# Overfull experts' further blocks between the 29th and the 30th expert, in a two-layer encoder kernel

## The chip, the cores and the metric

One core of a Trainium2 chip runs the whole kernel in one launch. The metric is device time in microseconds (us); lower is better. Engines are TensorE (PE), VectorE (DVE), ScalarE (ACT), GpSimd (POOL) and SyncE (SP). SP here does nothing but wait on semaphores and issue transfers.

## The reference, cut to what matters

Two layers over 256 tokens of width 1024, all in float32. The first half of a layer is attention; the second is a mixture of 32 experts. A token takes the best of 4 groups and in it the best 2 of 8 experts:

```
g_sel = argmax(t @ w_rg + b_rg)                  # one group of 4
top_v, top_i = top_k(e_logits[g_sel], 2)         # two of its 8 experts
hid = silu(xb @ w_gate[e]) * (xb @ w_up[e])      # (rows, 512)
y   = hid @ w_down[e]                            # (rows, 1024)
x   = x + sum over the two experts of weight * y
```

After the second layer the output is `rms_norm(x, norm_final)`; between the layers the next layer begins with `rms_norm(x, norm_mix)`. Which experts are crowded depends on the inputs alone.

## The kernel before, in words

**Experts.** The kernel reads each expert's three matrices once for each layer: gate, up and down, 2 MB each. It computes every expert for at most 32 tokens (`SLOTS`). Tokens are gathered by a matmul with a 0/1 matrix for four experts at a time (a quad, `gather(q)`), and after the quad its results are added into `x` by `combine(q)` on PE and four adds of 128x512 on DVE (`combined(q)`, line 1594). One expert on PE is `expert_up` (line 769), a transpose (line 974), and `expert_down` (line 777); ACT and DVE work between them and copy the result out (lines 1236 and 1634).

**Overfull experts.** Where an expert has more than 32 tokens, DVE lists the further blocks of 32 (`list_overs`): `over_n` holds how many, `over_e` which expert, `over_r` which block. Each engine loads `over_n` into a register and branches on it. An `over_round` gathers the block's tokens (line 989), does up, transpose and down, copies out (line 1254), multiplies by the weights (line 1008) and adds to `x` (line 1661). In the kernel before, this comes after all 32 experts and the last quad's combine; only then does DVE raise `x_final`, on which ACT waits before it squares the rows of `x` for the next norm (line 1038).

**Places for weights.** There are three: place 0 and place 1 are three slots each of a ring of six, place 2 (`LATE`) is a part of the tensor `late`. Expert e goes to place e % 3. SP issues all loads in one in-order queue (`expert`, lines 502 and 505): for expert e it waits until expert e-3 has done its up product, issues gate and up, waits until e-3 has done its down product and issues down. A further block's weights always go to place 2 (`over_weights`, line 565); before, place 2 is last used by expert 29 (counting from 0), so SP waits for expert 29's down product (line 569), then for the list, and issues them last of the layer. The next layer's projection weights (lines 525 and 526) go into `late` and into the ring, and SP waits for expert 30 and 31 to have left the ring's slots.

**Between the layers.** PE runs eight dummy matmuls (`keep_warm`, line 640), then waits for the normed rows `h` (line 1306) and transposes them (line 653). Before its last expert it also runs eight.

Of the kernel before, what the change touches and what calls it, by code (L numbers as in the profile page):

```python
# [25 lines left out]
ALU = mybir.AluOpType  # L26
# [3 lines left out]
P = 128  # L30
# [30 lines left out]

PLACES = 3
LATE = 2
TURNS_MIX = UNITS_MIX // RING
# [82 lines left out]
def build(nc, A, out):  # L147
    ds = bass.ds
    with ExitStack() as ctx:
# [185 lines left out]
        x_final = sem("x_final")  # L335
# [144 lines left out]
        def _(sp):  # L480
# [18 lines left out]
            def expert(l, e, i):  # L499

                if e % PLACES == LATE:
                    sp.dma_start(late_home(i), weights_of(l * E + e, i)).then_inc(late_in[i], 16)
                else:
                    s = 3 * (e % PLACES) + i
                    sp.dma_start(kw(s) if i == 2 else kn(s), weights_of(l * E + e, i)).then_inc(slot_in[s], 16)  # L505
# [6 lines left out]
            for l in range(DEPTH):  # L512
# [40 lines left out]

                for e in range(PLACES, E):
                    sp.wait_ge(gu_done, l * E + e - PLACES + 1)
                    expert(l, e, 0)
                    expert(l, e, 1)
                    sp.wait_ge(down_done, l * E + e - PLACES + 1)
# [8 lines left out]
                sp.wait_ge(down_done, l * E + E - PLACES + 1)  # L567
                sp.wait_ge(count_ready, l + 1)
                n = sp.value_load(over_n[0:1, 0:1], min_val=0, max_val=OVERS)
                with sp.If(n > 0):  # L570
                    over_weights(0)
                    sp.reg_add(over_sp, over_sp, 1)
                    with sp.If(n > 1):
                        with sp.Fori(1, OVERS) as item:
                            with sp.If(item < n):
                                sp.wait_ge(over_weights_used, sp.snap(over_sp))
                                over_weights(item)
                                sp.reg_add(over_sp, over_sp, 1)
# [56 lines left out]
        def _(pe):  # L635
# [147 lines left out]
            for l in range(DEPTH):  # L783
# [165 lines left out]
                gather(0)  # L949
                for e in range(E):  # L950
                    q, j = divmod(e, QUAD)
                    n = l * E + e
                    if e % PLACES == LATE:
                        gu, dn, arrives = late_gu, late_down, late_in
                        loaded = 16 * (l * TURNS_PLACE[LATE] + e // PLACES + 1)
                    else:
                        first = 3 * (e % PLACES)
                        gu, dn, arrives = ring[:, first:first + 2, :, :], kw(first + 2), slot_in[first:first + 3]
                        loaded = 16 * (l * TURNS_SLOT[first] + TURNS_MIX + e // PLACES + 1)
                    if j == 0:  # L960
                        pe.wait_ge(xg_act, l * QUADS + q + 1)
                    if e >= 2:
                        pe.wait_ge(ys_dve, n - 1)
                        pe.wait_ge(ys_act, n - 1)
                    if e == E - 1:
                        keep_warm(psS[:, 0, :], 8)
                    pe.wait_ge(arrives[0], loaded)
                    pe.wait_ge(arrives[1], loaded)
                    expert_up(lambda k: xg[q % 2][:, k, SLOTS * j:SLOTS * (j + 1)], gu, e % 2,
                              l * QUADS + q + 1 if j == 0 else None).then_inc(gu_done, 1)  # L970
                    if j == 0 and q:
                        combine(q - 1)
                    pe.wait_ge(hid_ready, n + 1)
                    pe.transpose(psO[:, 0, 0:P], hid[:, :], ident).then_inc(hidT_psum, 1)
                    pe.wait_ge(hidT_ready, n + 1)
                    pe.wait_ge(arrives[2], loaded)
                    expert_down(dn, e % 2).then_inc(down_done, 1)
                    if j == 2 and q + 1 < QUADS:
                        gather(q + 1)
                keep_warm(psS[:, 0, :], 2)  # L980
                combine(QUADS - 1)

# [31 lines left out]
                pe.wait_ge(count_ready, l + 1)  # L1014
                n_over = pe.value_load(over_n[0:1, 0:1], min_val=0, max_val=OVERS)
                with pe.If(n_over > 0):
                    pe.wait_ge(x_added, (l + 1) * ADDS_LAYER + X_LOADED)
                    pe.sem_inc(pe_marks, 1)
                    over_round()
                    with pe.If(n_over > 1):  # L1020
                        with pe.Fori(1, OVERS) as item:
                            with pe.If(item < n_over):
                                over_round()
                            with pe.Else():
                                pe.nop()
                    with pe.Else():
                        pe.nop()
                    pe.nop()
                with pe.Else():
                    pe.nop()  # L1030
# [3 lines left out]
        def _(act):  # L1034
# [42 lines left out]
            for l in range(DEPTH):  # L1077
# [148 lines left out]
                gathered(0)  # L1226
                for e in range(E):
                    q, j = divmod(e, QUAD)
                    n = l * E + e
                    act.wait_ge(gu_done, n + 1)  # L1230
                    act.activation(sg[:, :], psT[:, e % 2, 0:P], ACT.Silu).then_inc(sg_ready, 1)  # L1231
                    act.wait_ge(hidT_psum, n + 1)
                    act.activation(hidT[:, :], psO[:, 0, 0:P], ACT.Copy).then_inc(hidT_ready, 1)  # L1233
                    act.wait_ge(down_done, n + 1)
                    for g in range(2):
                        m = act.activation(ys[SLOTS * j:SLOTS * (j + 1), g * S:(g + 1) * S],  # L1236
                                           psT[SLOTS * g:SLOTS * (g + 1), e % 2, S:2 * S], ACT.Copy)
                    m.then_inc(ys_act, 1)
                    if j == 2 and q + 1 < QUADS:
                        gathered(q + 1)  # L1240

# [17 lines left out]
                act.wait_ge(count_ready, l + 1)  # L1259
                n_over = act.value_load(over_n[0:1, 0:1], min_val=0, max_val=OVERS)  # L1260
                with act.If(n_over > 0):
                    over_round()
                    with act.If(n_over > 1):
                        with act.Fori(1, OVERS) as item:
                            with act.If(item < n_over):
                                over_round()
                            with act.Else():
                                act.nop()
                    with act.Else():
                        act.nop()  # L1270
                    act.nop()
                with act.Else():
                    act.nop()

                act.activation(warm[:, :], eps_c[:, :], ACT.Sqrt)
                act.wait_ge(x_final, l + 1)
# [5 lines left out]
        def _(dve):  # L1282
# [84 lines left out]
            for l in range(DEPTH):  # L1367
# [251 lines left out]
                select(0)  # L1619
                dve.wait_ge(rank_psum, l * 2 + 2)  # L1620
                dve.tensor_copy(counts, psO[0:1, 1, S:S + E]).then_inc(counts_read, 1)
                gathered(0)
                select(1)
                list_overs()
                for e in range(E):
                    q, j = divmod(e, QUAD)
                    n = l * E + e
                    dve.wait_ge(sg_ready, n + 1)
                    dve.tensor_tensor(hid[:, :], sg[:, :], psT[:, e % 2, P:2 * P], ALU.mult).then_inc(hid_ready, 1)  # L1629
                    if j == 0 and q:  # L1630
                        combined(q - 1)
                    dve.wait_ge(down_done, n + 1)
                    for g in (2, 3):
                        m = dve.tensor_copy(ys[SLOTS * j:SLOTS * (j + 1), g * S:(g + 1) * S],  # L1634
                                            psT[SLOTS * g:SLOTS * (g + 1), e % 2, S:2 * S])
                    m.then_inc(ys_dve, 1)
                    if j == 2 and q + 1 < QUADS:
                        gathered(q + 1)
                        if q + 2 < QUADS:
                            select(q + 2)  # L1640
                combined(QUADS - 1)

# [23 lines left out]
                dve.wait_ge(x_added, (l + 1) * ADDS_LAYER + X_LOADED)  # L1666
                dve.wait_ge(count_ready, l + 1)
                n_over = dve.value_load(over_n[0:1, 0:1], min_val=0, max_val=OVERS)
                with dve.If(n_over > 0):
                    over_round(0)  # L1670
                    with dve.If(n_over > 1):
# [35 lines left out]
```

## Time and profile before

| | |
|---|---|
| median of 3 runs | 1357.44 us (1351.29 to 1360.57) |
| the profiled execution: its time | 1355.59 us |
| the profiled execution: its span | 1353.8 us |
| mean granted TensorE clock | 0.882 of full speed |
| busy: PE / DVE / ACT | 74% / 32% / 25% of the span |
| moved by DMA | 473.47 MB, mean 350 GB/s |

The span runs from the first to the last instruction; the time of the execution is 1.8 us longer. Times in the trace count from the span's start. Layer 0's experts run from about 210 to 663 us and layer 1's from about 865 to 1318 us, with a round for one further block behind them.

### The profile page before, as it was taken

Reading aid. Unit: us, or ns where it says so; the run is one execution under the profiler, and the core shown is the slowest. Engines: PE = TensorE matmul, PEld = TensorE weight load, DVE = VectorE, ACT = ScalarE, POOL = GpSimd, SP = SyncE. Lnnn points to the kernel's source line nnn. Section 1 sums busy time; section 2 is a strip of 40 time slices with the busy share of each in tenths; the row PEclk is TensorE's granted clock in tenths of the full one; section 3 lists DMA queues with packets and bytes.
Section 4 is the critical chain, followed back from the end, with each engine's and each line's share of the span. In section 5 each row is a group of like instructions: output and inputs, shape, how many; then the busy total and the mean of one; then the engine's idle time right before and its main releaser. Section 6 shows DMA issues by size and latency. Waiting matters only on the chain.

```text
span 1353.8 us, 22163 instructions
## 1 busy us (share of the span) xinstructions
PE 997.0 (74%) x9815; PEld 698.3 (52%) x9815; DVE 430.3 (32%) x855; ACT 334.2 (25%) x758; POOL 12.0 (1%) x24
## 2 busy tenths in 40 slices
PE   7999998756665755566799999876665666666565
PEld 6998885333333433233599889644332434334233
DVE  4587763211111111101357867521111111110111
ACT  4477542110111101010345863311010101101002
POOL 2000000000000000000000000000000000000000
PEclk9999999888878878787999999998787878888786
DMA  9944287999999999999993354799999999999991
GB/s 335 372 153 157 109 319 304 422 416 424 420 422 418 422 423 419 420 422 421 384 343 125 125 203 187 284 419 421 422 423 417 422 421 422 418 422 422 421 418 73
DMA packets 81152, 473.47 MB, mean 350 GB/s; under 512 B 3985, under 2 KB 6126, under 8 KB 64414
## 3 DMA queue, kind: packets, MB, share of 16 engines
q1 hardware_dynamic: 79472, 466.45, 85.0%
q0 software_dynamic: 1488, 5.48, 1.3%
q8 instruction: 81, 1.33, 0.4%
q14 instruction: 17, 0.14, 0.0%
q10 hardware_dynamic: 94, 0.07, 0.0%
HBM read 470.91 MB, written 1.07 MB: 349 GB/s over the span
## 4 chain that ended last, share of the span: by engine, by line
DMA 43%; PE 35%; SPq 11%; DVE 4%; ACT 4%; issue 1%; DVEq 0%; ACTq 0%
DMA ring<-in_w_exp_up_dram 42%; SPq L505 11%; PE psT L769 9%; PE psA L679 3%; PE psA L680 3%; PE psA L681 3%; PE psT L777 2%; PE psS L921 1%; PE psA L854 1%; ACT h L1055 1%; PE psA L855 1%; PE psA L856 1%; PE psS L718 1%; ACT gate_hi_r L1105 1%; DMA late<-in_w_in_dram 1%
## 5 line engine op out<-in xcount | busy, mean ns | idle before, releaser
L1629 DVE TENSOR_TENSOR late<-moe,psT 128x128 f32<-128x128 f32 x64 | 18.4, 288 | 532.1 <-ACT moe L1231 532.1
L769 PE MATMUL psT<-ring,late 128*32 128x256 f32 x1408 | 108.7, 476 | 88.1 <-DMA ring<-in_w_exp_up_dram 88.1
L769 PE MATMUL psT<-ring,hT 128*32 128x256 f32 x1408 | 105.3, 465 | 74.1 <-DMA ring<-in_w_exp_up_dram 74.1
L1231 ACT ACTIVATE moe<-psT 128x128 f32<-128x128 f32 x64 | 17.8, 278 | 534.1 <-PE psT L769 534.1
L769 PEld LDWEIGHTS psT<-ring,late 128*32 128x32 f32 x1408 | 60.9, 136 | 134.5 <-issue 122.2
L681 PE MATMUL psA<-hT_hi_r,ring_r 128*128 128x256 f32 x448 | 126.7, 283 | 0.0
L769 PEld LDWEIGHTS psT<-ring,hT 128*32 128x32 f32 x1408 | 58.8, 133 | 117.9 <-issue 103.0
L1634 DVE COPY hT<-psT 32x256 f32<-32x256 f32 x128 | 54.3, 424 | 166.3 <-PE psT L777 165.5
L777 PE MATMUL psT<-ring,late 128*32 128x256 f32 x1408 | 86.3, 386 | 17.3 <-ACT late L1233 16.0
L769 PE MATMUL psT<-late 128*32 128x256 f32 x640 | 57.4, 536 | 49.8 <-DMA late<-in_w_exp_up_dram 49.8
L681 PEld LDWEIGHTS psA<-hT_hi_r,ring_r 128*128 128x128 f32 x448 | 86.0, 192 | 0.0
L1236 ACT ACTIVATE hT<-psT 32x256 f32<-32x256 f32 x128 | 47.8, 373 | 135.5 <-PE psT L777 134.8
L769 PE MATMUL psT<-late,hT 128*32 128x256 f32 x640 | 51.0, 488 | 38.7 <-DMA late<-in_w_exp_up_dram 38.7
L679 PE MATMUL psA<-hT_hi_r,gate_hi_r 128*128 128x256 f32 x256 | 75.8, 296 | 2.5 <-DVE ring_r L1388 1.1
L680 PE MATMUL psA<-hT_r,gate_hi_r 128*128 128x256 f32 x256 | 72.7, 284 | 0.0
L769 PEld LDWEIGHTS psT<-late 128*32 128x32 f32 x640 | 30.2, 152 | 76.9 <-issue 74.3
L777 PEld LDWEIGHTS psT<-ring,late 128*32 128x32 f32 x1408 | 43.0, 110 | 51.1 <-ACT late L1233 29.2
L921 PE MATMUL psS<-moe,h 128*128 128x128 f32 x512 | 63.0, 283 | 3.0 <-DVE moe L1572 3.0
L921 PEld LDWEIGHTS psS<-moe,h 128*128 128x128 f32 x512 | 60.0, 196 | 9.5 <-issue 9.5
L769 PEld LDWEIGHTS psT<-late,hT 128*32 128x32 f32 x640 | 27.7, 140 | 61.1 <-issue 55.0
L679 PE MATMUL psA<-hT_hi_r,w_hi_r 128*128 128x256 f32 x208 | 59.1, 284 | 0.0
L680 PE MATMUL psA<-hT_r,w_hi_r 128*128 128x256 f32 x208 | 58.9, 283 | 0.0
(328 smaller groups left out, 1642.4 us busy)
## 6 DMA issues: line engine op xcount, KB each, us to landing
ring<-in_w_exp_gate_dram SPq DMA_DIRECT2D x44, 2048.0 KB, 34.3
ring<-in_w_exp_up_dram SPq DMA_DIRECT2D x44, 2048.0 KB, 30.7
ring<-in_w_exp_down_dram SPq DMA_DIRECT2D x44, 2048.0 KB, 34.5
late<-in_w_exp_up_dram SPq DMA_DIRECT2D x21, 2048.0 KB, 30.8
late<-in_w_exp_gate_dram SPq DMA_DIRECT2D x21, 2048.0 KB, 33.7
late<-in_w_exp_down_dram SPq DMA_DIRECT2D x21, 2048.0 KB, 34.6
ring<-in_w_in_dram SPq DMA_DIRECT2D x16, 2048.0 KB, 23.5
ring<-in_w_out_dram SPq DMA_DIRECT2D x4, 2048.0 KB, 8.4
```

Of the source, the lines that this page charges most:

```text
L505: sp.dma_start(kw(s) if i == 2 else kn(s), weights_of(l * E + e, i)).then_inc(slot_in[s], 16)
L679: pe.matmul(psA[:, n % 2, 0:S], hi[:, k, :], h_hi[:, k, :], start=(k == 0), stop=False)
L680: pe.matmul(psA[:, n % 2, 0:S], hi[:, k, :], h_lo[:, k, :], start=False, stop=False)
L681: i = pe.matmul(psA[:, n % 2, 0:S], lo[:, k, :], h_hi[:, k, :], start=False, stop=(k == KD - 1))
L718: m = pe.matmul(psS[:, c, t * S:(t + 1) * S], qm[:, t * P:(t + 1) * P], km, start=True, stop=True)
L769: m = pe.matmul(psT[SLOTS * g:SLOTS * (g + 1), b, 0:2 * P], x_cols(k), gu[:, :, k, g * P:(g + 1) * P], start=(k == 0), stop=(k == KD - 1))
L777: m = pe.matmul(psT[SLOTS * g:SLOTS * (g + 1), b, S:2 * S], hidT[:, SLOTS * j:SLOTS * (j + 1)], dn[:, j, g * S:(g + 1) * S], start=(j == 0 ...
L921: m = pe.matmul(psS[:, k // 4, k % 4 * P:(k % 4 + 1) * P], h[:, t, k * P:(k + 1) * P], sel[:, t, :, :].rearrange("p e s -> p (e s)"), star ...
L1231: act.activation(sg[:, :], psT[:, e % 2, 0:P], ACT.Silu).then_inc(sg_ready, 1)
L1236: m = act.activation(ys[SLOTS * j:SLOTS * (j + 1), g * S:(g + 1) * S], psT[SLOTS * g:SLOTS * (g + 1), e % 2, S:2 * S], ACT.Copy)
L1629: dve.tensor_tensor(hid[:, :], sg[:, :], psT[:, e % 2, P:2 * P], ALU.mult).then_inc(hid_ready, 1)
L1634: m = dve.tensor_copy(ys[SLOTS * j:SLOTS * (j + 1), g * S:(g + 1) * S], psT[SLOTS * g:SLOTS * (g + 1), e % 2, S:2 * S])
```

## The change

The expert loop's 30th expert (index 29, `LISTED`) gets the whole of `over_n` rounds in front of it on each engine. The places change for the last three: experts 29 and 30 take places 0 and 1, which experts 27 and 28 leave, and expert 31 takes place 2. SP issues, after expert 28's weights: the first further block's weights into place 2 once expert 26 has left it (if there is a block), then experts 29 and 30, then any other further blocks, then waits (if there was a block) until the last round has done with its weights, and issues expert 31. The two groups of waits for the next layer's weights count one expert less. The semaphore `x_final` is gone: the rounds end before the last quad's combine. The round itself is not changed.

```
 PLACES = 3
 LATE = 2
+LISTED = E - 3
+def place_of(e):
+    return e % PLACES if e < LISTED else e - LISTED
...
                     elif l:
                         if u % 3 == 2:
-                            sp.wait_ge(down_done, l * E - 1 + u // 3)
+                            sp.wait_ge(down_done, l * E - 2 + u // 3)
                         else:
-                            sp.wait_ge(gu_done, l * E - 1 + u // 3)
+                            sp.wait_ge(gu_done, l * E - 2 + u // 3)
...
+                def next_turn(e, before):
+                    sp.wait_ge(gu_done, l * E + before + 1)
                     expert(l, e, 0)
                     expert(l, e, 1)
+                    sp.wait_ge(down_done, l * E + before + 1)
                     expert(l, e, 2)
...
+                for e in range(PLACES, LISTED):
+                    next_turn(e, e - PLACES)
+                sp.wait_ge(down_done, l * E + LISTED - PLACES + 1)
                 sp.wait_ge(count_ready, l + 1)
                 n = sp.value_load(over_n[0:1, 0:1], min_val=0, max_val=OVERS)
                 with sp.If(n > 0):
                     over_weights(0)
...
+                next_turn(LISTED, LISTED - 2)
+                next_turn(LISTED + 1, LISTED - 1)
+                with sp.If(n > 0):
                     with sp.If(n > 1):
...
+                    sp.wait_ge(over_weights_used, sp.snap(over_sp))
+                    sp.sem_inc(sp_marks, 1)
...
+                for i in range(3):
+                    expert(l, E - 1, i)
```

On PE, with the same on ACT and DVE (there with `x_added` for the 7th quad ahead of the list, and without the two last waits):

```
+                def listed_rounds():
+                    pe.wait_ge(count_ready, l + 1)
+                    n_over = pe.value_load(over_n[0:1, 0:1], min_val=0, max_val=OVERS)
+                    with pe.If(n_over > 0):
+                        pe.wait_ge(x_added, l * ADDS_LAYER + (QUADS - 1) * (2 * TT) + (ADDS_MIX + X_LOADED))
+                        pe.wait_ge(wT_ready, l * QUADS + QUADS)
+                        pe.wait_ge(ys_dve, l * E + LISTED)
+                        pe.wait_ge(ys_act, l * E + LISTED)
+                        over_round()
...
                     if e >= 2:
                         pe.wait_ge(ys_dve, n - 1)
                         pe.wait_ge(ys_act, n - 1)
+                    if e == LISTED:
+                        listed_rounds()
                     if e == E - 1:
                         keep_warm(psS[:, 0, :], 8)
...
                 act.activation(warm[:, :], eps_c[:, :], ACT.Sqrt)
-                act.wait_ge(x_final, l + 1)
...
-                dve.sem_inc(x_final, 1)
                 norm_rows(l + 1)
```

## Rows read from the trace of the kernel before

**Rows 1.** The page: the span, and the DMA engines' busy tenths in 40 slices.
```profile
span 1353.8 us, 22163 instructions
...
DMA  9944287999999999999993354799999999999991
```
**Rows 2.** The tile late on SP's queue, by line: count, ns min/median/max, first and last start.
```profile
L565 SPq DMA_DIRECT2D late<-in_w_exp_gate_dram x1: 3266/3266/3266, 1287.1 to 1287.1; - x1
```
**Rows 3.** The chain that ended last, in order of time: start us, us, what.
```profile
1265.85 7.99 SPq L505
1273.89 31.74 DMA ring<-in_w_exp_up_dram
1305.76 3.69 PE psT L769 x64
```
**Rows 4.** SP's queue, the further block's down matrix: issue, and landing with that before it.
```profile
1291.73 1.52 SPq L565 DMA_DIRECT2D late<-in_w_exp_down_dram  x1
...
DMA to landing us min/median/max: 29.5/31.9/34.2
```
**Rows 5.** Timeline of layer 1's end: start us, us, what, [idle before <-releaser].
```profile
1271.91 0.85 DVE L1634 COPY hT<-psT 32x256 f32<-32x256 f32 x2 [1.75 <-PE psT L777]
...
1276.11 6.19 PE L769 MATMUL psT<-late 128*32 128x256 f32 x64 [4.27 <-DMA late<-in_w_exp_up_dram]
...
1299.79 3.72 PE L640 MATMUL psS<-tab 128*128 128x256 f32 x16
...
1310.88 1.93 PE L777 MATMUL psT<-ring,late 128*32 128x256 f32 x32 [0.41 <-ACT late L1233]
...
1317.59 0.69 DVE L1594 TENSOR_TENSOR x<-x,psS 128x512 f32<-128x512 f32 x1 [0.17 <-PE psS L946]
1320.56 0.40 DVE L1650 TENSOR_SCALAR kdup<-tab,rank 128x32 f32 x2 [2.28 <-issue]
...
1321.42 6.32 PE L989 MATMUL psS<-kdup,h 128*128 128x32 f32 x32 [3.87 <-DVE kdup L1652]
...
1337.77 1.54 ACT L1254 ACTIVATE gain_ffn<-psT 32x256 f32<-32x256 f32 x4 [2.05 <-PE psT L777]
...
1343.79 0.69 DVE L1661 TENSOR_TENSOR x<-x,psA 128x512 f32<-128x512 f32 x1 [0.62 <-PE psA L1008]
1345.04 1.06 ACT L1038 ACTIVATE hT<-x 128x1024 f32<-128x1024 f32 x1 [4.22 <-DVEq L1682]
...
1346.83 1.28 DVE L1306 SCALAR_TENSOR_TENSOR h<-x,rs,gain_mix 128x1024 f32<-128x1024 f32 x1
...
1348.23 1.28 DVE L1306 SCALAR_TENSOR_TENSOR h<-x,rs,gain_mix 128x1024 f32<-128x1024 f32 x1
```
**Rows 6.** Timeline of layer 0's end and layer 1's beginning.
```profile
660.93 0.69 DVE L1594 TENSOR_TENSOR x<-x,psA 128x512 f32<-128x512 f32 x1 [0.17 <-PE psA L946]
...
662.65 0.69 DVE L1594 TENSOR_TENSOR x<-x,psS 128x512 f32<-128x512 f32 x1 [0.17 <-PE psS L946]
664.55 1.06 ACT L1038 ACTIVATE hT<-x 128x1024 f32<-128x1024 f32 x1 [3.90 <-DVEq L1682]
...
666.20 5.41 PE L640 MATMUL psO<-tab 128*128 128x256 f32 x16 [3.59 <-issue]
...
671.45 1.04 PE L653 MATMUL psT<-tab,h 128*128 128x128 f32 x8
...
675.31 1.06 ACT L1087 ACTIVATE w_hi_r<-ring 128x1024 fp32r<-128x1024 f32 x1
```
**Rows 7.** Line 526 on SP's queue, the first projection block of layer 1: issue and landing.
```profile
L526 SPq DMA_DIRECT2D ring<-in_w_in_dram x1: 12082/12082/12082, 641.3 to 641.3; - x1
...
DMA to landing us min/median/max: 24.5/24.5/24.5
```
**Rows 8.** Timeline of PE where two experts' weights are there already, layer 0.
```profile
224.56 1.93 PE L777 MATMUL psT<-ring,late 128*32 128x256 f32 x32 [0.37 <-ACT late L1233]
...
231.36 1.93 PE L777 MATMUL psT<-late 128*32 128x256 f32 x32 [0.37 <-ACT late L1233]
```

More of the change, by code:

```diff
@@ L947, in combine @@
                                       ys[:, half * 512:(half + 1) * 512], start=True, stop=True).then_inc(comb_done, 1)
[L949 to L981, printed above, removed]
                 def over_round():
@@ L1026, in _ @@
                     with pe.Else():
                         pe.nop()
-                    pe.nop()
-                with pe.Else():
-                    pe.nop()
+                gather(0)
+                for e in range(E):
+                    q, j = divmod(e, QUAD)
+                    n = l * E + e
+                    if place_of(e) == LATE:
+                        gu, dn, arrives = late_gu, late_down, late_in
+                        loaded = 16 * (l * TURNS_PLACE[LATE] + turn_of(e) + 1)
+                    else:
+                        first = 3 * place_of(e)
+                        gu, dn, arrives = ring[:, first:first + 2, :, :], kw(first + 2), slot_in[first:first + 3]
+                        loaded = 16 * (l * TURNS_SLOT[first] + TURNS_MIX + turn_of(e) + 1)
+                    if j == 0:
+                        pe.wait_ge(xg_act, l * QUADS + q + 1)
+                    if e >= 2:
+                        pe.wait_ge(ys_dve, n - 1)
+                        pe.wait_ge(ys_act, n - 1)
+                    if e == LISTED:
+                        listed_rounds()
+                    if e == E - 1:
+                        keep_warm(psS[:, 0, :], 8)
+                    pe.wait_ge(arrives[0], loaded)
+                    pe.wait_ge(arrives[1], loaded)
+                    expert_up(lambda k: xg[q % 2][:, k, SLOTS * j:SLOTS * (j + 1)], gu, e % 2,
+                              l * QUADS + q + 1 if j == 0 else None).then_inc(gu_done, 1)
+                    if j == 0 and q:
+                        combine(q - 1)
+                    pe.wait_ge(hid_ready, n + 1)
+                    pe.transpose(psO[:, 0, 0:P], hid[:, :], ident).then_inc(hidT_psum, 1)
+                    pe.wait_ge(hidT_ready, n + 1)
+                    pe.wait_ge(arrives[2], loaded)
+                    expert_down(dn, e % 2).then_inc(down_done, 1)
+                    if j == 2 and q + 1 < QUADS:
+                        gather(q + 1)
@@ L1033, in _ @@
+                keep_warm(psS[:, 0, :], 2)
+                combine(QUADS - 1)
         @block.scalar
@@ L1257, in over_round, with listed_rounds @@
                     act.nop()
[L1259 to L1268, printed above, removed]
+                def listed_rounds():
+                    act.wait_ge(count_ready, l + 1)
+                    n_over = act.value_load(over_n[0:1, 0:1], min_val=0, max_val=OVERS)
+                    with act.If(n_over > 0):
+                        over_round()
+                        with act.If(n_over > 1):
+                            with act.Fori(1, OVERS) as item:
+                                with act.If(item < n_over):
+                                    over_round()
+                                with act.Else():
+                                    act.nop()
+                        with act.Else():
+                            act.nop()
+                        act.nop()
@@ L1269, in _ @@
                     with act.Else():
                         act.nop()
-                    act.nop()
-                with act.Else():
-                    act.nop()
+                gathered(0)
+                for e in range(E):
+                    q, j = divmod(e, QUAD)
+                    n = l * E + e
+                    if e == LISTED:
+                        listed_rounds()
+                    act.wait_ge(gu_done, n + 1)
+                    act.activation(sg[:, :], psT[:, e % 2, 0:P], ACT.Silu).then_inc(sg_ready, 1)
+                    act.wait_ge(hidT_psum, n + 1)
+                    act.activation(hidT[:, :], psO[:, 0, 0:P], ACT.Copy).then_inc(hidT_ready, 1)
+                    act.wait_ge(down_done, n + 1)
+                    for g in range(2):
+                        m = act.activation(ys[SLOTS * j:SLOTS * (j + 1), g * S:(g + 1) * S],
+                                           psT[SLOTS * g:SLOTS * (g + 1), e % 2, S:2 * S], ACT.Copy)
+                    m.then_inc(ys_act, 1)
+                    if j == 2 and q + 1 < QUADS:
+                        gathered(q + 1)
@@ L1677, in _ @@
                     with dve.Else():
                         dve.nop()
-                    dve.nop()
-                with dve.Else():
-                    dve.nop()
-                dve.sem_inc(x_final, 1)
+                select(0)
+                dve.wait_ge(rank_psum, l * 2 + 2)
+                dve.tensor_copy(counts, psO[0:1, 1, S:S + E]).then_inc(counts_read, 1)
+                gathered(0)
+                select(1)
+                list_overs()
+                for e in range(E):
+                    q, j = divmod(e, QUAD)
+                    n = l * E + e
+                    if e == LISTED:
+                        listed_rounds()
+                    dve.wait_ge(sg_ready, n + 1)
+                    dve.tensor_tensor(hid[:, :], sg[:, :], psT[:, e % 2, P:2 * P], ALU.mult).then_inc(hid_ready, 1)
+                    if j == 0 and q:
+                        combined(q - 1)
+                    dve.wait_ge(down_done, n + 1)
+                    for g in (2, 3):
+                        m = dve.tensor_copy(ys[SLOTS * j:SLOTS * (j + 1), g * S:(g + 1) * S],
+                                            psT[SLOTS * g:SLOTS * (g + 1), e % 2, S:2 * S])
+                    m.then_inc(ys_dve, 1)
+                    if j == 2 and q + 1 < QUADS:
+                        gathered(q + 1)
+                        if q + 2 < QUADS:
+                            select(q + 2)
@@ L1683, in _ @@
+                combined(QUADS - 1)
                 norm_rows(l + 1)
```

102 lines of the change are left out of this document (32 added, 70 removed).

## The prediction

> **What bounds the kernel now.** I read the page first. The DMA line is at 9 through two long stretches, with gaps where attention runs [rows 1]: each layer's 32 experts are a stream of weights, and PE waits for it. The chain of waits says the same at one expert's size. SP is released by expert 28's up product, is 8.0 us in an issue, the next up matrix lands 31.7 us after that, and PE starts at once [rows 3]. That up product is expert 31's. Expert 29's began at 1276.11 after 4.27 us of idling for DMA [rows 5], so two experts take 1305.76 - 1276.11 = 29.65 us, 14.8 each. Within the stream nothing on PE, ACT or DVE costs anything; a place's release counts only if the stream would otherwise run dry.
>
> The second view is who issued what into `late`. The further block's weights were issued once, at 1287.1, in layer 1 [rows 2]; layer 0 has none, since line 565 has no second start. So the change has two unequal parts: in layer 1 a real round moves, in layer 0 only the question whether there is one.
>
> The third view is the timeline behind each layer's last expert, where no stream covers anything.
>
> **Layer 1: what is on the path now.** The last weights are the round's down matrix, issued at 1291.73 and landed 34.2 us later (the higher figure; 29.5 is the up matrix), at 1325.9 [rows 4]. Expert 31 is finished before that: down product at 1310.88, last add at 1317.59 + 0.69 = 1318.28. DVE needs 2.28 us for its registers and branch, PE starts the gather at 1321.42, and the last add of the round ends at 1343.79 + 0.69 = 1344.48 [rows 5]. Gather to last add is thus 23.1 us, and nothing in it waits for a weight: the up product began 7.6 us behind the gather's start, at 1329, after all had landed.
>
> **Layer 1: with the change.** The bytes are the same and come in the order 28, the block, 29, 30, 31, so the last to land is expert 31's down matrix at about 1325.9, its up matrix at 1305.6 + 14.8 = 1320.4. The release of the last place is now the round itself, so it has to be placed in time. DVE copies expert 28 out until 1271.91 + 0.85 = 1272.76 [rows 5]; plus 2.28 for registers and 0.86 for the 0/1 matrices, the gather starts at 1275.9, level with PE's own 3.87 us of branching. The block's weights take the stream's slot behind 28, landing 1276.1 + 5 = 1281; its up product needs them at 1275.9 + 7.6 = 1283.5: not late. The round's results are copied out (1337.77 + 1.54 - 1321.42 = 17.9 us behind the gather's start) at 1293.8, and there SP issues expert 31. At that time experts 29's down and 30 are still to come, until about 1276.1 + 5 + 29.65 = 1310.8. So **the queue holds about 15 us of work** when the last issue joins it: no gap. The round ends on PE at 1275.9 + 23.1 = 1299. Experts 29 and 30 landed meanwhile or do so by 1310.8. With weights there, PE needs 231.36 - 224.56 = 6.8 us for one [rows 8]: 29 is done by 1306, 30 by about 1314, the eight dummies take 3.72 [rows 5] and PE is ready at 1318, before 1320.4.
>
> Then expert 31 is the end: down product at 1325.9, and from there as now, 1318.28 - 1310.88 = 7.4 us to the last add: 1333.3. **Against 1344.48 that is 11.2 us less.**
>
> **The norm behind it.** ACT now waits for `x_final` and squares both rows after the last add: 1345.04 - 1344.48 = 0.56, then 1.79 to the first normed row (1346.83), and the second ends at 1348.23 + 1.28, in all 5.0 us after the last add [rows 5]. With the semaphore gone, ACT squares row 0 when the second of the four adds is done, 1.7 us before the last. Only row 1 is left: some 0.1 + 1.79 + 1.28 = 3.2 us. Gain 1.8. The switch of ACT's table is hidden behind the combine before and after.
>
> **Layer 0.** There is no round, but the questions stand in the tail. The last add ends at 662.65 + 0.69 = 663.34, ACT squares at 664.55 (1.21 later), and PE idles 3.59 us, "issue", before its eight dummies, which then take 5.41 us instead of 3.72; the first transposes start at 671.2, though by the steps above the first normed row was there at 664.55 + 1.79 + 1.28 = 667.6 [rows 6, 5]. So PE's branch sets the end of this layer. Moved, the dummies follow the combine at 662.6 and end at 666.3. Row 0 of `x` is complete at 660.93 + 0.69 = 661.6, so its norm is ready behind DVE's last add: 663.34 + 0.3 + 1.28 = 665.0, and row 1's at 666.5. The transposes start at 666.3: **4.9 us less**. If the dummies keep their 5.41 us they start at 668.0, 3.2 less; that is the lower end. What could be late next is weights: the first projection block was issued at 641.3 and landed 24.5 later, 665.8 [rows 7], while ACT reads it at 675.31 [rows 6], 670.4 with the change. Covered by 4.6 us. All later loads are released by PE's progress and move with it.
>
> **What is moved costs nothing, and its cover.** The questions (3.6 us on PE, 2.3 on DVE [rows 5, 6]) now stand before expert 29, where PE idles 4.27 us and DVE longer. Expert 29 is issued when 27's up product is done instead of 26's. That is one expert of lead less (14.8 of the present 8.0 + 31.7 = 39.7 us [rows 3]), and SP has expert 28's matrices still in the stream then. Without that cover each us of lateness would be one of time. The queue is shorter than now for the last three experts, never empty.
>
> The Trainium skill, "Runtime: NRT & Kernel Launch", section "Instruction fetch mechanics", says that a taken branch outside the fetched window stalls the engine until a DMA has brought its target. By that rule the move sets such fetches in the middle of the busiest stretch, on SP too, and gives back time in both layers' tails; the idle time marked "issue" in layer 0 agrees with it.
>
> **Sum.** 11.2 + 1.8 + 4.9 = 17.9 us from 1355.59 us, the profiled execution's own time (span 1353.8 plus 1.8): 1337.7. The median of the runs shown is 1.85 higher, so 1339.6. Bounds: the layer 0 part is 3.2 to 4.9; the layer 1 part is 11.2 if PE is ready at 1320.4, and up to 5 less otherwise (below). Its upper end is 12: the last matrix landed 5.5 us behind expert 31's up matrix as placed above, and in mid-stream a matrix takes 14.8 / 3 = 4.9.
>
> **Rivals.**
> *PE catches up too slowly (1 in 10).* After idling, PE needed 6.19 us for an up product that takes 3.69 warm [rows 3, 5]. If 29 and 30 run so, each takes 9.3 and the dummies 5.4: 1299 + 18.6 + 5.4 = 1323, and expert 31's down product comes at 1328 to 1331, 2 to 5 us later. Against: PE is busy for 23 us of the round just before. Time 1342 to 1345.
>
> *Layer 0's part doesn't pass through (1 in 12).* Attention in layer 1 is a chain of PE, ACT and DVE; a lower granted clock, or projections landing after the bias transfer, could absorb 4.9. For: DMA is full there too. Against: no wait for DMA stands behind the transposes, and the margin is 4.6. Time 1344.5.
>
> *Slower: the stream runs dry (1 in 20).* SP is in order, and expert 31's matrices, the final norm's gains and in layer 0 the next projections stand behind its waits and branches. Each us by which the block's weights are used up after about 1310.8 is a us of empty queue and a us of time; I place it at 1293.8. It decides against the change only from 1310.8 + 17.9, some 35 us late, or if SP's branches under a full queue stop it for over 15 us before expert 29 in both layers. Such a case gives 1360 to 1375. No engine's branch in these rows is longer than PE's 3.87 us [rows 5].
>
> *Branches cost more in mid-stream, by the page's rule (1 in 20).* If each of PE's and SP's jumps costs twice the 3.6 us, the round ends some 7 us later, at 1306, and PE reaches expert 31 at 1325 instead of 1320.4: 5 us lost, 1344.5, and still faster.
>
> **Numbers.** My case has the remaining 0.72: 1339.6, alone 1335 to 1344. The first, second and fourth rival lie at 1342 to 1345; the slower one is left out. Range 1333 to 1348, which takes in the runs' own spread about the median. About 1% (13.6 us) is what a measurement of this kernel can tell from no change. Faster by more: nearly all of my case and half of the three rivals near the line, 0.81; within: 0.14; slower: 0.05.
>
> **What would show it.** Right: line 565's issues near 1245, the gather near 1276 (all minus 5), DMA full until some 1320, expert 31's down product the last and its last add 7.4 us later, one row squared before the last add, PE's dummies in layer 0 straight behind the combine. Wrong: a dip of DMA between the round's end and expert 31's landing, PE reaching expert 31 with weights already there, or transposes in layer 1 at the old distance from the last add.

## The result, and the profile after

The changed kernel takes 1338.77 us (median of 4 runs, 1337.19 to 1340.32), beside 1355.68 us for the kernel before (4 runs). The ratio is 0.9874, with a 95% interval of 0.9836 to 0.9912: faster, by 16.9 us. A later set gave 0.9861 (0.9837 to 0.9886).

The two profiled executions have spans of 1353.8 and 1336.9 us, again 16.9 apart, so the traces can account for the whole. The end of layer 1, in the timeline (start us, us, what, idle before and releaser):

```profile
1267.30 0.86 DVE L1710 COPY hT<-psT 32x256 f32<-32x256 f32 x2 [1.75 <-PE psT L800]
...
1270.48 7.03 PE L978 MATMUL psS<-kdup,h 128*128 128x32 f32 x32 [3.25 <-DVE kdup L1660]
...
1289.69 6.82 PE L997 MATMUL psA<-gain_ffn,wv 32*128 32x512 f32 x8 [1.75 <-ACT gain_ffn L1267]
...
1290.28 0.43 SPq L513 DMA_DIRECT2D late<-in_w_exp_up_dram  x1
...
1296.55 0.69 DVE L1669 TENSOR_TENSOR x<-x,psA 128x512 f32<-128x512 f32 x1 [1.02 <-PE psA L997]
1298.25 6.32 PE L792 MATMUL psT<-ring,late 128*32 128x256 f32 x64 [1.74 <-issue]
...
1307.73 3.64 PE L792 MATMUL psT<-ring,late 128*32 128x256 f32 x64
...
1314.65 3.72 PE L663 MATMUL psS<-tab 128*128 128x256 f32 x16
...
1318.30 3.66 PE L792 MATMUL psT<-late 128*32 128x256 f32 x64
...
1323.38 1.93 PE L800 MATMUL psT<-late 128*32 128x256 f32 x32 [0.37 <-ACT late L1299]
...
1329.10 1.06 ACT L1067 ACTIVATE hT<-x 128x1024 f32<-128x1024 f32 x1 [1.45 <-DVE x L1626]
...
1330.10 0.69 DVE L1626 TENSOR_TENSOR x<-x,psS 128x512 f32<-128x512 f32 x1 [0.17 <-PE psS L969]
```

The round (gather at line 978, its last add at 1296.55) now stands between experts 28 and 29, three experts (line 792, the up products) follow, the last of them behind eight dummies (line 663, listed as x16), and the layer ends with expert 31's down product and its own last add at 1330.79. In [rows 5] the layer ended with the round's add at 1344.48. ACT squares row 0 at 1329.10, before the last add. SP issues expert 31 at 1290, inside the round. The two of its matrices that matter land like this (SP's queue, line 513, the window of the down matrix's issue at 1290.75: the up matrix 26.6 us after its issue at 1290.28, the down matrix 31.1 us after its own):

```profile
DMA to landing us min/median/max: 26.6/28.8/31.1
```

So up lands at 1316.9 and down at 1321.9, and yet PE begins the up product at 1318.3, right behind its dummies, without idling: **PE is late by 1.4 us.** From the round's gather on it never waits for DMA before that.

The end of layer 0, which answers to [rows 6]:

```profile
661.84 3.62 PE L663 MATMUL psO<-tab 128*128 128x256 f32 x16
...
662.04 0.69 DVE L1626 TENSOR_TENSOR x<-x,psS 128x512 f32<-128x512 f32 x1 [0.17 <-PE psS L969]
...
662.84 1.28 DVE L1338 SCALAR_TENSOR_TENSOR h<-x,rs,gain_mix 128x1024 f32<-128x1024 f32 x1
...
665.29 1.04 PE L676 MATMUL psT<-tab,h 128*128 128x128 f32 x8
```

The dummies follow the combine at once, and the transposes start 665.29 - 662.04 = 3.25 us behind the last add's start; in [rows 6] it was 671.45 - 662.65 = 8.80.

**Ledger of the 16.9 us**, each as a distance before minus the same distance after:

| stretch | us gained |
|---|---|
| start to layer 0's last add (662.65; 662.04) | 0.6 |
| last add to the first transposes of layer 1 (8.80; 3.25) | 5.5 |
| transposes to expert 28 of layer 1 (1260.17 - 671.45; 1255.83 - 665.29) | -1.8 |
| expert 28's up product to the layer's last add (84.3; 75.0) | 9.3 |
| last add to the second normed row (5.0; 3.0) | 2.0 |
| normed row to the end (4.3; 3.1) | 1.2 |

The third line is mostly one matmul group: layer 1's first gather took 5.26 us in this execution and 3.81 in the one before, though nothing in it changed. The fourth line rests on one profiled execution of each kernel; how far it varies comes up with the prediction below.

### The profile page after: what moved, and what is told of

Same layout as the page of the kernel before. It is cut to its first block, busy times and chain, and to the rows that moved or that the text cites. A ratio compares the mean times of both kernels' runs of the same rounds, so it can differ in the third digit from the quotient of the medians.

```text
span 1336.9 us, 22165 instructions
## 1 busy us (share of the span) xinstructions
PE 989.3 (74%) x9815; PEld 693.1 (52%) x9815; DVE 429.9 (32%) x855; ACT 334.2 (25%) x758; POOL 11.5 (1%) x24
## 4 chain that ended last, share of the span: by engine, by line
DMA 43%; PE 36%; SPq 10%; DVE 4%; ACT 4%; issue 1%; DVEq 0%; ACTq 0%
DMA ring<-in_w_exp_up_dram 40%; SPq L516 10%; PE psT L792 10%; PE psA L702 3%; PE psA L703 3%; PE psA L704 3%; DMA late<-in_w_exp_up_dram 2%; PE psT L800 2%; DMA ring<-in_w_in_dram 1%; PE psA L877 1%; ACT h L1084 1%; PE psA L878 1%; PE psA L879 1%; PE psS L944 1%; PE psS L741 1%
## 5 line engine op out<-in xcount | busy, mean ns | idle before, releaser
L792 PE MATMUL psT<-ring,late 128*32 128x256 f32 x1408 | 111.0, 482 | 88.7 <-DMA ring<-in_w_exp_up_dram 80.7
L800 PE MATMUL psT<-ring,late 128*32 128x256 f32 x1408 | 86.7, 387 | 17.3 <-ACT late L1299 15.9
L792 PE MATMUL psT<-late 128*32 128x256 f32 x640 | 52.0, 496 | 42.7 <-DMA late<-in_w_exp_up_dram 42.7
L792 PE MATMUL psT<-late,hT 128*32 128x256 f32 x640 | 47.1, 459 | 39.8 <-DMA late<-in_w_exp_up_dram 39.8
```

The lines of the kernel that those rows point to most:

```text
L792: m = pe.matmul(psT[SLOTS * g:SLOTS * (g + 1), b, 0:2 * P], x_cols(k), gu[:, :, k, g * P:(g + 1) * P], start=(k == 0), stop=(k == KD - 1))
L800: m = pe.matmul(psT[SLOTS * g:SLOTS * (g + 1), b, S:2 * S], hidT[:, SLOTS * j:SLOTS * (j + 1)], dn[:, j, g * S:(g + 1) * S], start=(j == 0 ...
```

## The experiments

The theory: PE's question held layer 1's start; the squares under the adds are worth their length; the round now costs only its bytes; the stream has spare work when expert 31 is issued. The rivals: `x_final` or the order of the places made the gain of layer 0; the round on PE is still on the path; the lead of the issue matters by itself. Medians within one set ran on one chip, beside its own runs of the kernel before: 1355.17 us in the first set, 1356.29 in the second, 1355.59 in the third.

**PE asks once more behind the last combine (first set).**

```
                 combine(QUADS - 1)
+                pe.wait_ge(count_ready, l + 1)
+                n_over = pe.value_load(over_n[0:1, 0:1], min_val=0, max_val=OVERS)
+                with pe.If(n_over > OVERS - 1):
+                    over_round()
...
```

> The changed kernel, in which PE alone loads over_n once more after the last quad's combine and branches over a body that is never taken. Theory (PE's question in the tail of layer 0 is what held layer 1's transposes back): PE idles some 3.5 us again before its eight dummies, these run at a lower clock, and the first transposes of layer 1 stand 9 us instead of 3.2 us behind the start of the last add of layer 0 (665.3 - 662.0 now, 671.2 - 662.65 in the kernel before); 5 to 6 us slower than the changed kernel, and nothing in layer 1, where PE has no work behind its last combine. Rival (ACT's late squares, through x_final, held layer 1 back): under 1 us slower.

1343.85 us, ratio 0.9918 (0.9903 to 0.9932); the changed kernel had 1338.77 and 1336.11 in its two sets. The timeline of layer 0's end:

```profile
661.14 0.69 DVE L1641 TENSOR_TENSOR x<-x,psS 128x512 f32<-128x512 f32 x1 [0.17 <-PE psS L969]
...
665.02 5.41 PE L663 MATMUL psO<-tab 128*128 128x256 f32 x16 [3.92 <-issue]
670.27 1.04 PE L676 MATMUL psT<-tab,h 128*128 128x128 f32 x8
```

PE idles 3.92 us, the dummies are back at 5.41 us, and the transposes stand 9.1 us behind the last add's start. One question on one engine gives back 5.9 us there, the whole gain of layer 0. The rival, that ACT's late squares held layer 1 back, falls.

**ACT squares late (first set).**

```
                 act.activation(warm[:, :], eps_c[:, :], ACT.Sqrt)
+                act.wait_ge(x_added, (l + 1) * ADDS_LAYER + X_LOADED)
```

> The changed kernel, in which ACT waits for the last add of the last quad before it squares either row, as x_final made it do. Theory (row 0's square under the last two adds is worth its own length): in layer 1 the second normed row ends some 4.7 to 5 us behind the last add instead of 3.0, 1.7 to 2 us of time; in layer 0 the first normed row moves from 1.5 to 3.3 us behind the last add, past PE's dummies, so 1 to 1.5 us more there. In all 2.7 to 3.5 us slower than the changed kernel. Rival (layer 0 is held by the dummies alone): 1.7 to 2 us in all.

1338.00 us, ratio 0.9872 (0.9857 to 0.9887): no slower than the changed kernel's 1338.77, where 2.7 to 3.5 us more were expected. The trace does show the cost where it was looked for, though smaller:

```profile
1327.56 0.69 DVE L1627 TENSOR_TENSOR x<-x,psS 128x512 f32<-128x512 f32 x1 [0.17 <-PE psS L969]
1328.28 1.06 ACT L1067 ACTIVATE hT<-x 128x1024 f32<-128x1024 f32 x1 [3.17 <-DVE x L1627]
...
1331.45 1.28 DVE L1339 SCALAR_TENSOR_TENSOR h<-x,rs,gain_mix 128x1024 f32<-128x1024 f32 x1
```

The second row ends 1332.73 - 1328.25 = 4.5 us behind the last add instead of 3.0, so 1.5 us in layer 1; in layer 0 the transposes start 3.8 us behind the last add's start (665.26 - 661.42) instead of 3.25, 0.6 us. Those 2.1 us are lost in the 2 to 3 us by which executions of one kernel differ elsewhere: here expert 29's up product took 4.94 us, in the changed kernel's two profiles 6.32 and 6.54. The early square is shown in the timeline, not in the time.

**The kernel before without the question in layer 0 (second set).** On SP, PE, ACT and DVE:

```
+                if l:
                     pe.wait_ge(count_ready, l + 1)
...
```

> The kernel before, in which no engine asks for further blocks in layer 0 (its list is empty on these inputs); x_final is still raised and waited for, and layer 1 is as it was. Theory: the dummies of PE follow the last combine at once and end about 3 us behind the last add; the first normed row, squared late, is ready 3.3 us behind it, so layer 1's transposes start some 4.5 us earlier than in the kernel before: 4 to 5 us faster. Rival (the gain of layer 0 came from issuing and placing the last experts otherwise): no faster.

1350.78 us, ratio 0.9960 (0.9942 to 0.9978), 5.5 us faster. The distance from last add to transposes is 662.78 - 659.53 = 3.25, as in the changed kernel:

```profile
659.53 0.69 DVE L1597 TENSOR_TENSOR x<-x,psS 128x512 f32<-128x512 f32 x1 [0.17 <-PE psS L947]
659.59 1.06 ACT L1040 ACTIVATE hT<-x 128x1024 f32<-128x1024 f32 x1 [2.52 <-DVEq L1686]
```

ACT squares row 0 at 659.59, before the last add has ended: with the question, DVE's own wait for the last add left layer 0 too, so `x_final` came as soon as the adds were issued. The experiment is therefore the whole of layer 0's tail, not the question with `x_final` kept; the late squares alone were worth 0.6 us of this distance in the experiment before, and the other 0.4 or so between the expected 4.5 and the 5.5 stays open. With the first experiment it brackets layer 0's part: 5.5 us taken from the old kernel, 5.9 given back by the new.

**The round left out of both kernels (second set).**

```
-                    st.then(dve.tensor_scalar(item_is, items, 0.0, None, ALU.is_gt))
+                    st.then(dve.tensor_scalar(item_is, items, 1e6, None, ALU.is_gt))
```

> The kernel before with its list emptied, so that the further block in layer 1 is left out (its tokens' share is missing from the output): 6.3 MB less, and no round. Theory: expert 31's last add ends the layer as it did at 1318.3, the norm follows: 26 us faster than the kernel before, all of it round, since the block's weights landed beside it.

> The changed kernel with its list emptied, so that the further block in layer 1 is left out (its tokens' share is missing from the output). Theory (in the changed kernel the block costs the stream its 6.3 MB, 14.8 us at 422 GB/s, and at most 2 us more through PE's lateness): 15 to 17 us faster than the changed kernel, and 6 to 9 us faster than the kernel before with its list emptied (both layers' tails). Rival (the round's 23 us on PE are still on the path): 20 us or more faster than the changed kernel.

The kernel before: 1326.46 us, ratio 0.9781 (0.9755 to 0.9808), 29.8 us faster. The changed kernel: 1321.45 us, ratio 0.9738 (0.9711 to 0.9766), 17.3 us faster than the changed kernel's first median, 1338.77, and 14.7 faster than its second, 1336.11, which is from another chip. So **a further block cost about 30 us where it stood and costs 15 to 17 where it stands now**, 14.8 of which is its weights in the stream. The traces agree better with the expected sizes than the medians do. From layer 1's first gather to its last add, the kernel before has 481.7 us and 455.8 without the round: 25.9. The 2.8 us that its gather comes earlier lie where nothing differs, and the rest of the difference lies behind the last add. Without a block the two kernels are 5.0 apart, less than the 6 to 9 expected; the profiled execution of the changed one had the slow gather (5.44 us), worth 1.6, but whether the medians have it too is not known.

**Expert 31 issued later (second and third set).** The wait shown is for expert 30's up product; with `LISTED + 1` it is for expert 29's.

```
+                if l:
+                    sp.wait_ge(gu_done, l * E + LISTED + 2)
                 for i in range(3):
                     expert(l, E - 1, i)
```

> The changed kernel, in which SP in layer 1 waits for expert 30's up product (at 1311.4) before it issues expert 31, instead of issuing at 1289.9 when the block's weights are used: 21.5 us later. Theory (the stream held 15 to 17 us of work at 1289.9, up to about 1307): the DMA engines stand still for some 5 us and start anew with about 2 us of latency, expert 31's down matrix lands 6 to 8 us later, 5 to 7 us slower. Rival (issue needs to be early, the lead matters by itself): slower by the full 21 us.

> The changed kernel, in which SP in layer 1 waits for expert 29's up product (at 1304.6) before it issues expert 31, 14.7 us later than the changed kernel does. Theory (the stream holds work until about 1307): the engines never stand still, expert 31's up matrix lands at most 1 us later than without the wait, under 1.5 us slower. Rival (the delay counts as soon as the lead shrinks): the wait for expert 30's product, 21 us later, cost 9 us; in proportion this one would cost 6.

Behind expert 30's product: 1347.71 us, ratio 0.9936 (0.9914 to 0.9958), 8.9 slower than the changed kernel's first median, more than forecast. Behind expert 29's: 1335.36 us, ratio 0.9853 (0.9828 to 0.9877), beside 1336.11 for the changed kernel on the same chip: nothing. In proportion it would have been 6, so that rival falls. The lead is worth little until the stream runs dry; what it is worth, some 2 us at the landing, PE's lateness hid (below). The windows of the later issue (stretch; length; busy time of PE, its weight loads, DVE, ACT and POOL; granted clock, DMA share, GB/s) show where that is:

```profile
1300.00:1302.00 2.00, 2.00 (x24) 1.12 (x20) 0.00 (x0) 0.00 (x0) 0.00 (x0) 0.50 0.52 207
1302.00:1304.00 2.00, 1.28 (x20) 0.41 (x10) 0.29 (x1) 0.28 (x1) 0.00 (x0) 0.98 0.30 123
1304.00:1306.00 2.00, 1.63 (x33) 1.01 (x36) 0.00 (x0) 0.28 (x1) 0.00 (x0) 1.00 0.09 29
1306.00:1308.00 2.00, 2.00 (x44) 1.23 (x40) 0.85 (x2) 0.75 (x2) 0.00 (x0) 1.00 0.00 0
```

The engines thin out from 1300, stand still from 1306, and SP issues at 1309.84. The timeline has the rest of the price:

```profile
1309.84 0.33 SPq L513 DMA_DIRECT2D late<-in_w_exp_gate_dram  x1
...
1323.65 6.46 PE L794 MATMUL psT<-late 128*32 128x256 f32 x64 [6.87 <-DMA late<-in_w_exp_up_dram]
```

Counted from layer 1's first gather, PE begins this product at 467.0 us, and at 460.6 in the changed kernel's second profile: 6.4 us from the queue. The other 2.8 are that PE, after 6.87 us of idling, ran it in 6.46 us instead of 3.66. Only the queue had been counted in what was expected. With the earlier of the two waits the share fell to 0.5 to 0.7 for 6 us, expert 31's up matrix landed some 2 us later than in the changed kernel, and PE's own lateness (2.1 us in the changed kernel's second profile) hid it:

```profile
1298.70 0.33 SPq L513 DMA_DIRECT2D late<-in_w_exp_gate_dram  x1
...
1312.70 3.66 PE L794 MATMUL psT<-late 128*32 128x256 f32 x64 [0.26 <-DMA late<-in_w_exp_up_dram]
```

**Fewer dummies (first and third set).** First without the eight before expert 31 of layer 1, then also five instead of eight between the layers:

```
-                    if e == E - 1:
+                    if e == E - 1 and l == 0:
                         keep_warm(psS[:, 0, :], 8)
...
-                    keep_warm(psO[:, 0, :], 8)
+                    keep_warm(psO[:, 0, :], 5)
```

> The changed kernel without the eight dummy matmuls that stand before expert 31 in layer 1. Theory (after the change PE arrives late at expert 31: its up matrix landed at 1316.9, PE began at 1318.4, straight behind 3.7 us of dummies): the up product starts when the weights land, the down product is then bound by its matrix (landing 4.9 us behind), 1.5 us faster. Rival (the dummies are still needed for the clock): PE idles 2.2 us, up takes 5 to 6 us instead of 3.7 and the down product 3.9 instead of 1.9 us, 0.5 to 3 us slower.

> The same without the eight dummies before expert 31 of layer 1, and with five instead of eight between the layers, where the first normed row was ready at 664.1 and PE came out of its dummies at 665.4. Theory: another 1 to 1.2 us faster than without the first eight alone, 2.5 us faster than the changed kernel. Rival (clock): five dummies leave PE idle for some 0.3 us only, so no loss from it is expected in layer 0; if it is slower than the kernel without the first eight alone, the dummies carried the clock into the projections.

> The kernel with fewer dummies once more (none before expert 31 of layer 1, five between the layers), beside the changed kernel. Theory: PE was late by some 1.5 us at expert 31 and by 1.1 to 1.7 us between the layers, together 2.5 to 3.5 us faster than the changed kernel on the same chip. Rival (the first difference was between chips and calls): under 1 us.

> The changed kernel once more, beside the two below on one chip. Its four runs gave 1337.2 to 1340.3; another median in 1336.5 to 1340 is expected. In its first profile the first gather of layer 1 took 5.26 us where nine other profiles but one have 3.81; if that is chance, the next profile has 3.81.

Without the first eight: 1336.35 us, ratio 0.9861 (0.9842 to 0.9881). With both: 1333.03 us, ratio 0.9841 (0.9823 to 0.9859), and again 1333.26 us, 0.9831 (0.9807 to 0.9855), beside the changed kernel's 1336.11, 0.9861 (0.9837 to 0.9886), on one chip. Without the first eight alone, the ratio is that of the changed kernel's second set, so no median shows their 1.5 us by themselves; the trace does, in that PE now waits for the weights, and it is still at full clock:

```profile
1315.83 3.66 PE L792 MATMUL psT<-late 128*32 128x256 f32 x64 [2.77 <-DMA late<-in_w_exp_up_dram]
```

In the second, layer 1's transposes stand 663.53 - 661.39 = 2.1 us behind the last add's start instead of 3.25:

```profile
661.20 2.32 PE L663 MATMUL psO<-tab 128*128 128x256 f32 x10
661.39 0.69 DVE L1626 TENSOR_TENSOR x<-x,psS 128x512 f32<-128x512 f32 x1 [0.17 <-PE psS L969]
...
663.53 1.09 PE L676 MATMUL psT<-tab,h 128*128 128x128 f32 x8
```

Both halves do in the traces what was expected. This kernel, with both, beats both of the others: 2.9 us less than the changed one on the same chip, 22 us less than the one before. The changed kernel's second profile had its first gather of layer 1 at 3.81 us, so the 5.26 was chance.

**A longer round (third set).** On the kernel with fewer dummies:

```
                     pe.wait_ge(over_dve, o * 6 + 6)
+                    keep_warm(psS[:, 0, :], 8)
```

> The kernel with fewer dummies, with eight dummy matmuls (3.7 us warm, 5.4 us cold) added on PE at the end of the round. Theory (PE has 1.7 us of slack before expert 31 once the other dummies are gone): expert 31's up product starts 2 to 3.7 us later than without them, unless the dummies warm the clock and give back up to 2.5 us in expert 29's up product; 0 to 2.5 us slower than the kernel with fewer dummies. Rival (the round lies wholly beside the stream): no slower at all, and PE still idle for DMA before expert 31.

1335.64 us, ratio 0.9853 (0.9826 to 0.9880), 2.4 us above the same without them, in intervals that overlap.

```profile
1293.07 5.30 PE L663 MATMUL psS<-tab 128*128 128x256 f32 x16 [0.78 <-DVE x L1670]
...
1312.74 3.64 PE L792 MATMUL psT<-late 128*32 128x256 f32 x64
```

PE comes to expert 31 with no idle time left. Counted from layer 1's first gather, its up product starts at 458.7 us in both kernels (1312.74 - 854.03 here, 1312.89 - 854.20 in the third set's other): the dummies took 5.3 us and gave it back in expert 29's up product, which fell from 6.5 to 4.1 us, and in slack. So the profile shows no cost and the medians a small one, which stays open. What the profile does show is how little slack PE has here: 1.75 us of waiting for DMA before this product without the added dummies, none with them.

## Why the prediction was right or wrong

**The sum.** 17.9 us were forecast from terms of 11.2, 1.8 and 4.9, and 16.9 measured. That the time nevertheless came 0.8 us below the forecast 1339.6 is luck: the forecast was set off from 1357.44, the median of three runs, and the four runs beside the result have 1355.68.

**Layer 0: 4.9 forecast, 5.5 found.** Right in mechanism; two experiments give 5.5 and 5.9. The first normed row was begun 0.1 us behind the last add instead of the 0.3 assumed, and the dummies, straight behind the combine, ran in 3.62 us. The Trainium skill, "Runtime: NRT & Kernel Launch", section "Instruction fetch mechanics", has a taken branch out of the fetched window stall its engine; the idle 3.92 us behind a branch that jumps over a body never run agree with it, though no run here separates the fetch from the register load.

**Questions and loads in mid-stream at no cost:** right for the stream, where DMA stays at 0.99 to 1.04 of full through the round. On PE it was not quite so: DVE's 1.45 us before the gather and the 1.0 us between the round's last add and expert 29's first matmul stand in the chain that brought PE to expert 31 1.4 us late. They cost nothing once the dummies are gone and PE waits for DMA again.

**The stream has work when expert 31 is issued:** right. SP issued at 1289.9; forecast, in the time of the kernel before, 1293.8, less 4.3 by which everything now came earlier. "About 15 us" was right at its end (the engines stand still 16 to 17 us behind the issue's place) and rough at its edge, where they thin out about 5 us sooner.

**The layer 1 part: 11.2 forecast, 9.3 found.** This is the step that missed. It read "PE is ready at 1318, before 1320.4"; in the same time scale (4.3 us added) PE was ready at 1322.6. Two terms were mis-sized. The round, forecast at 23.1 us from gather to last add, took 1297.24 - 1270.48 = 26.8, 2.5 of the excess in its last eight products. And expert 29 behind it, forecast at the warm 6.8 us, took 1307.9 - 1298.25 = 9.6, its up product alone 6.32. The windows of the changed kernel show the granted clock behind both (the last three numbers are granted clock, DMA share, GB/s):

```profile
1270.00:1278.00 8.00, 7.46 (x34) 6.98 (x34) 0.42 (x3) 0.03 (x1) 0.00 (x0) 0.50 1.04 433
...
1290.00:1298.00 8.00, 6.51 (x8) 1.89 (x6) 2.75 (x4) 0.00 (x0) 0.00 (x0) 0.50 1.00 421
1298.00:1306.00 8.00, 6.67 (x68) 3.35 (x69) 0.29 (x1) 0.55 (x2) 0.00 (x0) 0.64 1.04 427
1306.00:1318.00 12.00, 10.91 (x145) 7.03 (x145) 1.99 (x5) 2.05 (x6) 0.00 (x0) 1.00 0.92 382
```

Both ends of the round ran at the lower of the clock's levels, 1.2 GHz; in the kernel before its last part had a mean of 0.84:

```profile
1339.00:1344.50 5.50, 4.30 (x8) 1.25 (x8) 2.75 (x4) 1.79 (x3) 0.00 (x0) 0.84 0.00 0
```

So the eight products of the round took 6.82 us instead of 4.30. Duration and clock had been carried over as one number.

The round ran cold in its old place too. In the kernel before without the question in layer 0 it stands behind the last expert as ever, and it took 1339.07 - 1312.44 = 26.6 us:

```profile
1312.44 6.92 PE L990 MATMUL psS<-kdup,h 128*128 128x32 f32 x32 [4.14 <-DVE kdup L1655]
...
1332.12 6.22 PE L1009 MATMUL psA<-gain_ffn,wv 32*128 32x512 f32 x8 [1.75 <-ACT gain_ffn L1256]
...
1338.38 0.69 DVE L1664 TENSOR_TENSOR x<-x,psA 128x512 f32<-128x512 f32 x1 [1.02 <-PE psA L1009]
```

All ten profiles with the round moved have 26.8, so the 23.1 of the one trace that the prediction could read is the exception, and no run shows what makes it. With it the 9.3 us are uncertain too. By the ratios (0.9960 less 0.9874 or 0.9861, of 1356 us) the changed kernel is 11.7 or 13.4 us below the kernel before without that question; less the norm's 2.0 that leaves 9.7 or 11.4 for this part, where each ratio is uncertain by 2 to 5 us. What the trace shows for certain is PE's lateness, and its price: the down product began 1.5 us after its matrix had landed (1323.38, 1321.9), and in the time of the kernel before that matrix landed 0.3 us later than placed (1326.2 against 1325.9). Together these are the 1.8 us by which the last add came later than forecast, 1335.1 against 1333.3.

The first rival, that PE catches up too slowly, was given 1 in 10; its mechanism took place in part, and cost the 1.4 us by which PE was late. The argument against it, that PE is busy all through the round, is what fell: PE was busy and still at the lower clock.

**The norm: 1.8 forecast, 2.0 found** in the timeline, and not to be seen in medians. The other 1.2 of the tail is the output's way to memory, and -1.8 stands at the gather and beside it; neither comes from the change. With the 0.6 before layer 0's last add they cancel, and layer 0's excess made up a part of the miss in layer 1, so the total looks closer than its terms are. That too is luck.

**The other rivals.** Layer 0's part did pass through attention (distance from transposes to the gather 191.3 us before, 191.6 after). The stream did not run dry; made to, it cost 9 us for 21 of delay. Branches in mid-stream took no longer than in the tail: 1.45 us on DVE, where it had been 2.28, and 1.74 on PE behind the round.

## What to carry to other kernels

Work that may or may not occur, with its branches, belongs where every engine is waiting for a stream, but its transfers should then be placed so that whatever waits for its buffer still joins a queue with work left; here about 15 us of work were in it, and a delay of 15 us cost nothing that could be measured, as PE was itself late by the 2 us that it cost the landing. A branch stands in the tail's path even if its body never runs: 5.9 us for one on PE, with the dummy matmuls that ran cold behind it. A duration read from one trace holds only for the clock of that trace: look whether other executions of the same instructions have it too. After such a move, look again at every filler: eight dummies placed before an idle engine had become work in front of a late one.

## What the runs showed of the hardware

PE can be busy in the profile and still be granted half its clock. Through the round's gather (matmuls of 32 columns, 7.46 of 8 us busy) and its 32-row products with waits between (6.51 of 8 us) the granted clock was 0.50, that is 1.2 GHz, and expert 29 behind it began cold. The Trainium skill, "TensorE: Matmul & The Clock Gate", section "Part 1: The HAM clock gate", has the gate follow how busy PE has lately been; expert 31's up product in the run that issued it latest, 6.46 us after 6.87 us of idling against 3.66, agrees, while the gather, nearly all busy by the profile, does not go with it as plainly.

Layer 1's first gather took 3.81 us in twelve of the fourteen profiles and 5.26 and 5.44 in two, with the same instructions before it. The granted clock over it was 1.00 in the kernel before, and 0.71 and 0.69 in those two.

SP's issue of expert 31's matrices took 0.33 to 0.43 us each (1290.28 above, landed 26.6 us later), and an issue took 8 us where the next matrix needed 31.7 us to land [rows 3]. Over those 8 us (1265.85 to 1273.80 in the kernel before) the DMA share stayed at 1.00, so the long issue cost the stream nothing.
